# Three sandwich norms at the tail of a hybrid encoder block: halves beside each other, row factors behind the products, and the last hidden tiles behind three down units

## The diff under test

Four things are changed, all in `tail_phase`.

Norms 0, 2 and 4 (behind a product). ACT and DVE each work on one bank of the product at a time. ACT squares the first bank while DVE multiplies the second one with the gain (`gain_of`), then they change places: ACT's second half waits for DVE's first, DVE's second for ACT's first. The squares of each half are summed apart and added with the mean. The row factor is then applied and added to `x` in one instruction per half.

Norms 1 and 3 (ahead of a product). DVE multiplies `x` with the gain alone (`gained`, two halves), and this is what is transposed and multiplied with the weights. The row factor is made beside that and applied behind the product: in the copy of the query (ACT, `scale=`; the 128 ** -0.5 of attention is put into the factor by one more small DVE instruction), and in ACT's silu and DVE's product for the FFN.

The last hidden piece. PE runs `fd` units 0, 1 and 2 before it transposes the last piece of hidden values.

The store. SP writes the output in two halves of 512 columns, each when its half of `x` is made.

ACT's scratch for squares is now `e.y_tok`, no longer `tmp`.

```diff
@@ sync
-            sp.wait_ge(x_made, 3)
-            sp.dma_start(e.out, x[:]).then_inc(out_done, 16)
-            sp.wait_ge(out_done, 16)
+            for h in range(2):
+                cols = slice(h * HALF, (h + 1) * HALF)
+                sp.wait_ge(x_made, 5 + h)
+                sp.dma_start(e.out[:, cols], x[:, cols]).then_inc(out_done, 16)
+            sp.wait_ge(out_done, 32)
@@ tensor
-            hidden_T(FFN // FN - 1)
             for n in range(FFT):
                 k = n // 2
+                if n == 3:
+                    hidden_T(FFN // FN - 1)
@@ scalar
+            def squares_of_halves(n, bank):
+
+                for h in range(2):
+                    if h:
+                        act.wait_ge(n_scaled, n + 1)
+                    go(junk[:, h * HALF:(h + 1) * HALF], e.ps[bank + h], ACT.Square, scale=float(D) ** -0.5, accum_out=st[:, n + 10 * h:n + 10 * h + 1]).then_inc(n_sq, 1)
...
-            squares_of(0, span(2, D))
+            squares_of_halves(0, 2)
             root(0)
...
-            act.wait_ge(x_made, 1)
+            act.wait_ge(x_made, 2)
+            act.wait_ge(n_sq, 2)
             squares_of(1, x[:])
+            high_of(1, span(6, D), hT_mm, 0, hT_copied)
             root(1)
-            high_of(1, span(6, D), hT_mm, 0, hT_copied)
             nc.scalar.preload_act_table_set(EXP_SET)
...
-            go(q[:], e.ps[0], ACT.Copy, scale=float(P) ** -0.5).then_inc(q_copied, 1)
+            act.wait_ge(n_rs, 2)
+            go(q[:], e.ps[0], ACT.Copy, scale=st[:, 1:2]).then_inc(q_copied, 1)
...
-                go(hid[:, n * FN:(n + 1) * FN], span(n % 2 * 2, FN), ACT.Silu).then_inc(silu, 1)
+                if n == 0:
+                    act.wait_ge(n_rs, 4)
+                go(hid[:, n * FN:(n + 1) * FN], span(n % 2 * 2, FN), ACT.Silu, scale=st[:, 3:4]).then_inc(silu, 1)
@@ vector
+            def gain_of(n, bank):
+
+                for h in (1, 0):
+                    cols = slice(h * HALF, (h + 1) * HALF)
+                    if h == 0:
+                        vec.wait_ge(n_sq, n + 1 + n // 2)
+                    tt(tmp[:, cols], e.ps[bank + h], rowg[:, NORM_ROWS[n], cols], ALU.mult).then_inc(n_scaled, 1)
...
-                stt(out=tmp[:], in0=src, scalar=st[:, n:n + 1], in1=rowg[:, NORM_ROWS[n]], op0=ALU.mult, op1=ALU.mult).then_inc(n_scaled, 1)
-                vec.wait_ge(n_scaled, n // 2 + 1)
-                tt(x[:], x[:], tmp[:], ALU.add).then_inc(x_made, 1)
+                vec.wait_ge(n_scaled, n + 2)
                 for h in range(2):
                     cols = slice(h * HALF, (h + 1) * HALF)
-                    stt(out=tmp[:, cols], in0=x[:, cols], scalar=st[:, n:n + 1], in1=rowg[:, NORM_ROWS[n], cols], op0=ALU.mult, op1=ALU.mult).then_inc(xn_made, 1)
+                    stt(out=x[:, cols], in0=tmp[:, cols], scalar=st[:, n:n + 1], in1=x[:, cols], op0=ALU.mult, op1=ALU.add).then_inc(x_made, 1)
+
+            def gained(n):
+
+                for h in range(2):
+                    cols = slice(h * HALF, (h + 1) * HALF)
+                    vec.wait_ge(x_made, 2 * (n // 2) + h + 1)
+                    tt(tmp[:, cols], x[:, cols], rowg[:, NORM_ROWS[n], cols], ALU.mult).then_inc(xn_made, 1)
...
+            gain_of(2, 0)
+            add_normed(2)
+            gained(3)
             low_of(0, span(6, D), hT_copied, 2, hT_lo)
+            norm_scale(3)
...
-                tt(part, span(n % 2 * 2 + 1, FN), part, ALU.mult).then_inc(hid_made, 1)
+                stt(out=part, in0=span(n % 2 * 2 + 1, FN), scalar=st[:, 3:4], in1=part, op0=ALU.mult, op1=ALU.mult).then_inc(hid_made, 1)
```

More of the change, by code:

```diff
@@ L1484, in tail_phase @@
         x, tmp, mixed, gst = sb("x_own", [P, D]), e.z[:, 4], e.bonus_v, e.gst
-        junk = tmp
+        junk = e.y_tok
         sg = e.sg
@@ L1716, in _ @@
             act.wait_ge(u_done, LAST["co"])
-            squares_of(2, span(0, D))
+            act.wait_ge(n_sq, 3)
+            squares_of_halves(2, 0)
             root(2)
-            act.wait_ge(x_made, 2)
+            act.wait_ge(x_made, 4)
+            act.wait_ge(n_sq, 5)
             squares_of(3, x[:])
+            high_of(0, span(6, D), hT_mm, 2, hT_copied)
             root(3)
             nc.scalar.preload_act_table_set(SILU_SET)
-            high_of(0, span(6, D), hT_mm, 2, hT_copied)
             def hidden_T(n):
@@ L1740, in _ @@
             act.wait_ge(u_done, LAST["fd"])
-            squares_of(4, span(6, D))
+            act.wait_ge(n_sq, 6)
+            squares_of_halves(4, 6)
             root(4)
@@ L1764, in norm_scale @@
             def norm_scale(n):
-                vec.wait_ge(n_sq, n + 1)
-                ts(st[:, n:n + 1], st[:, n:n + 1], 1.0 / D, EPS, ALU.mult, ALU.add).then_inc(n_ms, 1)
+                vec.wait_ge(n_sq, n + 1 + (n + 2) // 2)
+                if n % 2:
+                    ts(st[:, n:n + 1], st[:, n:n + 1], 1.0 / D, EPS, ALU.mult, ALU.add).then_inc(n_ms, 1)
+                else:
+                    ts(st[:, n:n + 1], st[:, n:n + 1], st[:, 10 + n:11 + n], EPS, ALU.add, ALU.add).then_inc(n_ms, 1)
@@ L1822, in _ @@
             vec.wait_ge(rows_in, 16 * 5)
-            add_normed(0, span(2, D))
-            vec.wait_ge(x_made, 1)
-            normed(1)
+            vec.wait_ge(u_done, LAST["wo"])
+            gain_of(0, 2)
+            add_normed(0)
+            gained(1)
             used("mkc")
             low_of(1, span(6, D), hT_copied, 0, hT_lo)
+            norm_scale(1)
             used("cq")
@@ L1837, in _ @@
             used("co")
-            add_normed(2, span(0, D))
-            vec.wait_ge(x_made, 2)
-            normed(3)
+            vec.wait_ge(u_done, LAST["co"])
+            gain_of(2, 0)
+            add_normed(2)
+            gained(3)
             low_of(0, span(6, D), hT_copied, 2, hT_lo)
+            norm_scale(3)
             def hidden_T(n):
@@ L1856, in _ @@
                 vec.wait_ge(u_done, LAST[f"f{n}u"])
-                tt(part, span(n % 2 * 2 + 1, FN), part, ALU.mult).then_inc(hid_made, 1)
+                stt(out=part, in0=span(n % 2 * 2 + 1, FN), scalar=st[:, 3:4], in1=part, op0=ALU.mult, op1=ALU.mult).then_inc(hid_made, 1)
             hidden_T(FFN // FN - 1)
             used("fd")
-            add_normed(4, span(6, D))
+            vec.wait_ge(u_done, LAST["fd"])
+            gain_of(4, 6)
+            add_normed(4)
 def blocks_of(w):
```

13 lines of the change are left out of this document (6 added, 7 removed).

## What the kernel has to compute

```python
def rms_norm(x, gain):
    y = x * lax.rsqrt(jnp.mean(x * x, axis=-1, keepdims=True) + NORM_EPS)
    return y * gain

x = x + rms_norm(mixed @ w_out, g_post_mix)                    # norm 0
h = rms_norm(x, g_pre_cross)                                   # norm 1
x = x + rms_norm(memory_cross_attention(h, m, w_q, w_kv, w_o), g_post_cross)  # norm 2
h = rms_norm(x, g_pre_ffn)                                     # norm 3
gate, up = split(h @ w_ffn_in, 2)                              # 1024 -> 2 * 2816
x = x + rms_norm((silu(gate) * up) @ w_ffn_out, g_post_ffn)    # norm 4
```

## Baseline

| | us |
|---|---|
| median of 3 runs | 942.59 (941.71 to 943.62) |
| time of the profiled execution | 942.81 |
| span of its slowest core (core 4) | 941.0 |
| spans of the eight cores | 927.9, 940.5, 940.7, 940.8, 941.0, 931.4, 931.8, 938.0 |
| PE busy | 844.2 (90%) |
| DVE busy | 591.8 (63%) |
| ACT busy | 452.2 (48%) |
| POOL busy | 122.3 (13%) |

### Profiler output for the unedited kernel

The page is one execution under the profiler, slowest core; times in us unless marked ns, Lnnn a source line. Parts: engine busy times, 40 slices in busy tenths (PEclk is TensorE's granted clock), DMA queues, the critical chain, the costliest instruction groups (busy, mean ns, idle before and its releaser), DMA issues. The chain is left out here.

```text
span 941.0 us, 20040 instructions; the slowest of 8 cores (927.9 to 941.0 us)
## 1 busy us (share of the span) xinstructions
PE 844.2 (90%) x8518; PEld 668.5 (71%) x8518; DVE 591.8 (63%) x1134; ACT 452.2 (48%) x664; POOL 122.3 (13%) x53
## 2 busy tenths in 40 slices
PE   1699999999999999999999999969986776699976
PEld 1478789779779779769769769525654665399965
DVE  2615786677677577577577677425384572278865
ACT  5435563463463463454454454243234363277764
POOL 0222312112212212112111111000061000000000
PEclk9899999999999999999999999989987787678878
DMA  8322312202212212112112112695444850379982
GB/s 248 115 76 83 101 49 91 90 29 88 76 44 86 75 49 83 61 54 89 58 51 91 37 51 81 210 335 154 154 121 145 271 180 16 123 236 328 327 332 91
DMA packets 37944, 117.04 MB, mean 124 GB/s; under 512 B 4032, under 2 KB 5072, under 8 KB 37856
## 3 DMA queue, kind: packets, MB, share of 16 engines
q1 hardware_dynamic: 32080, 103.69, 33.4%
q10 hardware_dynamic: 5776, 12.07, 4.2%
HBM read 115.17 MB, written 5.82 MB: 129 GB/s over the span
## 5 line engine op out<-in xcount | busy, mean ns | idle before, releaser
L735 PE MATMUL banks<-act_hi,w_hi 128*128 128x512 f32 (+1 forms) x528 | 204.5, 387 | 7.3 <-PEq L342 6.7
L737 PE MATMUL banks<-act_hi,w_lo 128*128 128x512 f32 (+1 forms) x528 | 187.2, 355 | 0.0
L736 PE MATMUL banks<-act_lo,w_hi 128*128 128x512 f32 (+1 forms) x528 | 186.5, 353 | 0.0
L199 DVE TENSOR_TENSOR unit_lo<-ring,unit_hi 128x704 fp32r<-128x704 f32 (+1 forms) x114 | 124.7, 1098 | 41.2 <-ACT unit_hi L191 38.9
L191 ACT ACTIVATE unit_hi<-ring 128x704 fp32r<-128x704 f32 (+1 forms) x114 | 103.5, 909 | 66.4 <-PE banks L211 52.6
L676 POOL TENSOR_TENSOR w_lo<-w_raw,w_hi 128x1024 fp32r<-128x1024 f32 x31 | 74.5, 2402 | 428.7 <-ACT w_hi L1000 428.7
L735 PEld LDWEIGHTS banks<-act_hi,w_hi 128*128 128x128 f32 x528 | 99.7, 189 | 36.5 <-issue 16.0
L737 PEld LDWEIGHTS banks<-act_hi,w_lo 128*128 128x128 f32 x528 | 99.7, 189 | 11.9
L736 PEld LDWEIGHTS banks<-act_lo,w_hi 128*128 128x128 f32 x528 | 100.0, 189 | 9.9 <-issue 1.9
L1251 DVE SCALAR_TENSOR_TENSOR state<-banks,chunk_decay,chunk_add 128x64 f32<-128x64 f32 x112 | 31.6, 282 | 83.7 <-PE banks L772 83.6
L1373 DVE TENSOR_TENSOR lane_products<-a_lanes,inverse_lanes 128x126 f32<-128x126 f32 (+22 forms) x248 | 77.6, 313 | 5.4
(11 more groups left out here) (289 smaller groups left out, 1542.0 us busy)
## 6 DMA issues: line engine op xcount, KB each, us to landing
ring<-in_units SPq DMA_DIRECT2D x54, 512.0 KB, 5.3
w_raw<-in_wblocks SPq DMA_DIRECT2D x51, 512.0 KB, 3.9
ring<-in_ffn_units SPq DMA_DIRECT2D x64, 352.0 KB, 6.3
ring<-in_mix_units SPq DMA_DIRECT2D x14, 512.0 KB, 16.4
bias_scratch<-ext_scratch SPq DMA_DIRECT2D x8, 640.0 KB
bias<-bias_scratch ACTq DMA_DIRECT2D x8, 640.0 KB, 4.0
x_tok<-in_x_win SPq DMA_DIRECT2D x8, 512.0 KB, 12.4
b_ring<-in_mix_units SPq DMA_DIRECT2D x8, 512.0 KB, 19.1
```

Of the source, the lines that this page charges most:

```text
L199: e.nc.vector.tensor_tensor(e.u_wlo[:, k % SPLIT_RING, part], e.ring[:, u % RING, part], e.u_whi[:, k % SPLIT_RING, part].bitcast(F32), AL ...
L735: mm(to, whi[:, s, kt], e.hi[:, kt, cols], start=kt == 0, stop=False)
L736: mm(to, whi[:, s, kt], e.lo[:, kt, cols], start=False, stop=False)
L737: last = mm(to, wlo[:, s, kt], e.hi[:, kt, cols], start=False, stop=kt == KT - 1)
```

## Expected

Bound by ACT/DVE chains while PE idles at norms, PE itself in the FFN, and DVE's order before the down product. Gains 1.7 + 2.9 + 2.5 + 0.9 - 1.0 = 7.0 us: 942.6 to 935.6, range 932.8 to 939.4.

## On the chip

Run time went down by 0.87%.

The changed kernel takes 934.68 us, the median of 4 runs (933.45 to 935.05), against 942.59 before: ratio 0.9913, 95% interval 0.9896 to 0.9931. Forecast were 935.6 and a range of 932.8 to 939.4. The profiled execution took 934.53 us, its slowest core 932.8 (before 942.81 and 941.0). Executions in which one die ran markedly longer at a lower clock stand in no ratio and no mean span here.

A forecast was written before the change was run, and what follows sets the result against it.

The forecast's parts named there:

- Norms 0 and 1: Between wo and the query product: shorter chain starts the transposes 1.7 us sooner, bounds 1.2 and 1.8.
- the clock's term: PE's granted clock takes back 0.6 us in the down product and 0.4 at norms 0 and 1, together -1.0 us.
- Norms 2 and 3: Between co and the FFN: transposes start at 816.1 in place of 818.97, 2.9 us gained, bounds 2.4 and 3.1.
- behind them the way to the product is unchanged: At norms 2 and 3: from the transposes' start to the FFN product still takes 2.53 us.
- The last hidden piece: Between FFN and down product: three units run first, unit 4 starts sooner, 2.5 us gained, bounds 0.7 and 2.7.
- the product of the last piece comes at 899.49 as now: Ahead of the last transposes: DVE's product of the last hidden piece keeps its time, since DVE's order is the same.
- Norm 4 and the store: At the kernel's end: second store issued 0.85 to 0.9 us sooner, 0.9 us gained, bounds 0.5 and 1.5.
- halves did not wait for each other: Rival at the norms: ACT's and DVE's halves wait for each other, 1.3 us more per crossed norm, 939.5; chance 0.05.
- PE did not stay at 1.2 GHz: Slower rival: PE stays at 1.2 GHz through the down product's start and on, 945.3 with six units; chance 0.03.
- The clock takes back half: Rival at norms and down product: lower granted clock leaves 3.7 us of gain, 938.9; chance 0.20.
- The moved units bring nothing: Rival in the down product: hidden product, unit 4's split or late loads set the pace, 938.5; chance 0.12.
- wrong if: Signs: FFN idling for loads, DVE waiting over 0.2 us within halves, clock near 0.5 behind unit 4 or 0.82 from unit 0.

The follow-up runs named there:

- the pair on one chip: Changed kernel with the last transposes again ahead of all down units, against those with whole rows or one store: last FFN to last down matmul 38.48 us against 36.6 and 36.7.
- the gap filled: Changed kernel plus 12 unread matmuls in PE's gap ahead of down unit 4: ratio 0.9916 to the kernel before.
- early banks: Changed kernel with last transposes ahead of down unit 6, norms 0, 2, 4 started on their product's first bank, second gain half beside the root: ratio 0.9893.
- the changed kernel on the second chip: Changed kernel run again unaltered on another chip: ratio 0.9973 to the kernel before, last FFN matmul to last down matmul 36.71 us.
- the load late: Changed kernel with ScalarE's table load ahead of norm 4 moved behind all splits of the down units: ratio 0.9919 to the kernel before.
- the later tiles: Changed kernel with table load behind the down splits, last transposes ahead of down unit 6, units 4 to 7 split before that piece's copy: ratio 0.9876.
- fillers at the norms: Unread matmuls where PE idles for norms and behind the scores: on the changed kernel 927.14 us, ratio 0.9832; on the one with early banks 926.22 us, 0.9786.

## Afterwards

### Why the prediction came out as it did

The total was 0.9 us off, the sum of terms that missed in both directions. In the tail's stretches 7.0 became 8.14: 0.14, 0.33 and 0.46 more at the norms and the store, 0.84 less in the last hidden piece with its share of the clock, 0.46 less in the query product, and 1.30 and 0.21 more in attention and the FFN, which had no term. That the sum came so close is in part luck.

*Norms 0 and 1: 1.7, measured 1.84.* The 1.7 priced the chain; part of what it gains is run at half speed in the query product, which is 0.86 longer. That stood in the clock's term (0.4, bound 0.8), and it came out just beyond the bound.

*Norms 2 and 3: 2.9, measured 3.23.* The chain itself is 2.83 us shorter (transposes 4.24 behind `co`, were 7.07; forecast 4.2). The step that failed is "behind them the way to the product is unchanged": the transposes ran faster, 1.54 for 1.97. With the longer idle times of 5.20 and 6.29 us they took 1.96 and 1.97 again. The parts undone say of what the gain is made: the factor behind the product 2.05 of chain, the halves 0.96, and 0.4 to 0.5 of PE's clock.

*The last hidden piece: 2.5, measured 1.06 on the first chip* (1.85 in the pair on one chip). The mechanism was right, and the start of unit 4 nearly so: it begins 2.3 us sooner in the mean (10.17 us behind the last FFN matmul, was 12.49). What was mis-sized is what lies behind it. I had put the return to 1.2 GHz behind the new gap in as the lower bound (1.7 lost) and priced the term without it. The window at 898.20 shows it, 0.66: in the mean 2.93 us of matmuls at 1.2 GHz lie behind unit 4 now, which costs 1.5, where before 2.12 us lay ahead of it. From unit 4 to the end the product takes 27.8 us instead of 26.6, and so 1.3 of the 2.3 went. Core 3, the only one without such matmuls, took 26.4 for it, the seven others 27.7 to 29.0. The idle ahead of unit 4 (3 forecast) is 2.91 on core 5, 2.8 in the mean.

A second step failed too, "the product of the last piece comes at 899.49 as now". I had read DVE as late only by its order. On core 4, from which the rows were taken, the splits ahead of that product also waited for loads, 2.2 us in four waits, the two longest of them here:

```profile
892.85 1.06 ACT L191 ACTIVATE unit_hi<-ring 128x1024 fp32r<-128x1024 f32 x1 [0.75 <-DMA ring<-in_units]
896.22 1.06 ACT L191 ACTIVATE unit_hi<-ring 128x1024 fp32r<-128x1024 f32 x1 [0.90 <-DMA ring<-in_units]
```

The product came 5.9 us behind the FFN's end there, 4.8 in the mean of the cores, and 4.4 in the changed kernel. So it was there nearly as soon as the three units were through, which took 4.5 us instead of 4.1, and the idle of 1.4 us ahead of the last transposes didn't come. A row of one core stood for all eight, and it was the latest.

*Norm 4 and the store: 0.9, measured 1.36.* The chain gave 0.8; the halves' landing gave the rest, since a half takes 2.0 us and not 2.6. The step that failed is that I gave the smaller transfer nothing. One store instead of two measures it: 0.58. The Trainium skill ("DMA: Bandwidth & Descriptors", the anatomy of one DMA) has a DMA cost a fixed part of about 2 us with the bytes on top. It gives this for a DMA that GpSimd issues, and the store here is issued by SyncE. The estimate by it, 1.5, was the nearer one. The landings of 2.0 and 2.6 us agree with 0.6 for the bytes of a half and differ in the fixed part, which comes out as 1.4 here.

*The clock: -1.0.* Its piece for the query product came out as 0.86, the one for the down product inside the 1.3 above. Missed altogether: attention and `co` became 1.30 us faster, since the scores ran at full clock, in 1.99 us on seven of the cores, where they had taken 3.17 to 3.68. The prediction priced the granted clock where the change touched the code, and not in the stretch behind. As the two stretches are one story, the loss of 0.4 in the forecast was a gain of 0.44.

*The clock rule of the skill* (the Trainium skill, "TensorE: Matmul & The Clock Gate", Part 1), by which dense work of a die's cores brings 13/16 for the whole die: the level agrees, 0.81 to 0.82. When it came does not: the changed kernel shows it over the FFN on all eight cores on the first chip, and on cores 0 and 1 alone on the second, where the six others, two of them of the same die, ran the same work at 1.00. Two cores held 0.81 from end to end in the down product with the gap filled, as the rule would have had it, and in the changed kernel's down product the clock was 0.97 between 902.9 and 908.0.

*The rivals.* The halves did not wait for each other, PE did not stay at 1.2 GHz. "The clock takes back half" described the down product alone (1.3 of 2.3); query product and attention gave 0.44 instead of taking. "The moved units bring nothing" failed at 1.06 to 1.85 in the stretch. Of the signs named as "wrong if", one was seen: 1.2 GHz behind unit 4, for some 3 us. PE idling in the FFN for loads wasn't there in this execution, but in others at full clock.

Still open: what makes an execution hold 0.81 in the FFN or not, and what that is worth in the whole time. No kernel here set it.

### What to carry to other kernels

Price a gap on TensorE twice: the idle time, and the matmuls behind it that run at 1.2 GHz. Here the second price of three gaps (two norms, one softmax) was about 8 us of mean span, as much as the whole change won in the tail, and matmuls that nobody reads bought it back. They paid there, where PE was not bound by loads, and brought nothing that the stretch shows ahead of the down product, where loads or 0.81 set the floor. When a chain is shortened, read the granted clock of the next stretches too, read a wait on more than one core, and let the smaller of two transfers have its own landing time.

### What the runs showed of the hardware

The bulk of the FFN takes nearly the same at either clock: at 0.81 the changed kernel ran 327 matmuls in 58.0 us (5.64 per us) with PE never idle, at 1.00 the kernel with early banks ran 321 in 55.0 us (5.84 per us) with PE idle 2.9 us, loading 322 GB/s. The difference is 3.5% of it, not the 23% of the clock. In the window at 1.00 ACT's splits waited for loads, in the one at 0.81 hardly (us in total, times, longest; first at 0.81, then at 1.00):

```profile
ACT unit_hi L191 <- DMA ring<-in_ffn_units: 0.3, 1, 0.3
ACT unit_hi L191 <- DMA ring<-in_ffn_units: 10.0, 20, 1.8
```

The clock of 0.81 came by pairs of cores, not by dies. In the changed kernel on the second chip it held cores 0 and 1 through the FFN and fell on 4 and 5 in the down product; with the load late it was 4 and 5, with the later tiles 2 to 5, with early banks 2 and 3, with fillers at the norms 6 and 7. The other cores of these executions did not have it.

Idle times of 3.3 us ahead of norm 1, 4.96 behind the scores and 4.24 behind `co` were each followed by matmuls at 1.2 GHz. With fillers in their place, which left 0.06 to 0.9 us of idle time, the query product, the value product and the start of the FFN ran at 2.4 GHz on the six cores that 0.81 spared. A squares pass that sums is followed on ScalarE by an instruction of 0.19 us that reads the sum; it begins 0.1 us ahead of the pass's recorded end, so the next pass of a half starts 0.73 us behind the first, whose own time is 0.60.
